# Four normalisations of a two-layer decoder trunk: identity products on TensorE, a PSUM bank per transposed chunk, first low parts on VectorE

## The diff under test

It changes five things around the normalisations.

- GpSimd no longer makes low parts. The first half of the mixer's weights gets its low part from VectorE in two pieces of 512 columns, one between the writing of `tok` and the first chunk of `xT`, one ahead of the low part of pair 2; the second half goes the ordinary way after the normalisation.
- Chunk m is transposed back into bank m and not m % 4, so that no transpose waits for a chunk to be read, and the mixer projection waits for chunks 0 and 1 only before it writes banks 0 and 1.
- The feed-forward layer waits for `x_low` pair by pair inside its first chunk; the first four chunks are taken out of the loop for this.
- ScalarE runs a root on one spare column, after the gates of each feed-forward layer and after the cross attention. ScalarE makes the high part of pair m // 2 right behind its own chunk m.
- TensorE multiplies the identity by itself (128 by 128, float32) 12 times ahead of the transposes back, after u = 0, 2 and 3, and 10 times behind them, after u = 0, 1, 2 and 3; the last normalisation of the second layer has neither. Nobody reads the results.

```diff
--- before.py
+++ after.py
@@ -266,7 +266,7 @@
         hi_x = signal("hi_x", 16, 4)
         lo_x = signal("lo_x", 16)
         hi_m = signal("hi_m", HALVES)
-        lo_m = signal("lo_m", HALVES - 2)
+        lo_m = signal("lo_m", HALVES - 1)
         lo_first = signal("lo_first", 2)
         hi_mem = signal("hi_mem", 2)
         lo_mem = signal("lo_mem", 2)
@@ -515,12 +515,6 @@
                 pos, index = 0, {"w16": 0, "w11": 0}
                 for name, count in (("w16", 22), ("w11", 16), ("w16", RING), ("w16", HEAD - RING), ("w16", XO - HEAD),
                                     ("w16", 4), ("w16", 22), ("w11", 16)):
-                    if pos == POS_MIX + RING:
-                        for q in range(2):
-                            pool.wait_ge(hi_m.sem, hi_m.upto(l, q + 1))
-                            nc.gpsimd.tensor_tensor(m_low[0][:, q, :], ring[:, POS_MIX % RING, 1024 * q:1024 * q + 1024],
-                                                    m_high[0][:, q, :].bitcast(F32), ALU.subtract)\
-                                .then_inc(lo_first.sem, 1)
                     if pos == POS_MIX + HEAD:
                         pool.wait_ge(o_psum.sem, o_psum.upto(l, after("win_dec", 3)))
                     elif pos == POS_MIX + XO:
@@ -584,22 +578,24 @@
 
                 def ffn_in(u):
 
-                    wait_apart(pe, "pe", lo_x.sem, lo_x.upto(l, 12 * u + 4))
-
                     def chunk(j, i):
                         pe.wait_ge(lo_w.sem, lo_w.upto(l, FFN_SLOTS * u + j + 1) + i)
 
                         pe.wait_ge(gate_done.sem, gate_done.upto(l, NF * u + j - 1) + i)
                         for half, done in ((0, a_psum), (1, w_used)):
                             for k in range(KD):
+                                if j + half == 0 and k % 2 == 0:
+                                    pe.wait_ge(lo_x.sem, lo_x.upto(l, 12 * u + k // 2 + 1))
                                 last = split_product(ps[:, 2 * (j % 2) + half, 0:T], j % 2, half * KD + k,
                                                      x_high[:, k, :], x_low[:, k, :], k == 0, k == KD - 1)
                             last.then_inc(done.sem, 1)
 
                     whole = NF // RING * RING
-                    with pe.Fori(0, whole // RING) as turn:
+                    for j in range(RING):
+                        chunk(j, 0)
+                    with pe.Fori(0, whole // RING - 1) as turn:
                         i = turn * RING
-                        for j in range(RING):
+                        for j in range(RING, 2 * RING):
                             chunk(j, i)
                     for j in range(whole, NF):
                         if l == 0 and u == 0 and j == whole:
@@ -636,10 +632,10 @@
 
                 def half_slot(q):
 
-                    if q < 2:
-                        pe.wait_ge(lo_first.sem, lo_first.upto(l, q + 1))
+                    if q == 0:
+                        pe.wait_ge(lo_first.sem, lo_first.upto(l, 1))
                     else:
-                        pe.wait_ge(lo_m.sem, lo_m.upto(l, q - 1))
+                        pe.wait_ge(lo_m.sem, lo_m.upto(l, q))
                     place = int(q >= H_XO)
                     return m_high[place][:, q % 2, :], m_low[place][:, q % 2, :]
 
@@ -651,11 +647,13 @@
                         free(m)
                         if m < 2 and x_at is not None:
                             x = x_dve if m else x_act
-                            pe.wait_ge(x.sem, x.upto(l, x_at))
+                            pe.wait_ge(x.sem, x.upto(l, x_at - 3))
                         for k in range(KD):
                             c = slice(k * P, (k + 1) * P)
                             if k == 4 and midway:
                                 midway(m)
+                            if k == 4 and q0 + m == 0:
+                                pe.wait_ge(lo_first.sem, lo_first.upto(l, 2))
                             if m == 0 and k % 2 == 0 and x_at is not None:
                                 pe.wait_ge(lo_x.sem, lo_x.upto(l, x_at + k // 2 + 1))
                             last = three(ps[:, m % 2, 0:n], wh[:, c], wl[:, c], high[:, k, :], low[:, k, :],
@@ -698,20 +696,28 @@
                         pass
                     back_to_tokens(u, KD - 1)
 
+                def stay_awake(n):
+
+                    for _ in range(n):
+                        mm(ps[:, 0, 0:P], ident[:], ident[:], start=True, stop=True)
+
                 def back_to_features(u):
 
+                    more = u < 3 or l < L - 1
+                    if u != 1 and more:
+                        stay_awake(12)
                     for m in range(KD):
                         if m in (0, 3, 4):
                             pe.wait_ge(norm_dve.sem, norm_dve.upto(l, 3 * u + (1, 0, 0, 2, 3)[m]))
                         if m in (0, 4):
                             pe.wait_ge(norm_act.sem, norm_act.upto(l, 2 * u + m // 4 + 1))
-                        if m >= 4:
-                            x = x_dve if m % 2 else x_act
-                            pe.wait_ge(x.sem, x.upto(l, 4 * u + m // 2 - 1))
                         for g in range(3):
                             w = min(P, T - P * g)
-                            last = tr(ps[:, m % 4, P * g:P * g + w], tok[0:w, g, P * m:P * m + P])
+                            last = tr(ps[:, m, P * g:P * g + w], tok[0:w, g, P * m:P * m + P])
                         last.then_inc(xt_psum.sem, 1)
+                    if more:
+                        pe.wait_ge(x_act.sem, x_act.upto(l, 4 * u + 1))
+                        stay_awake(10)
 
                 def projections():
                     def free(m):
@@ -1052,6 +1058,10 @@
                     fn(small[:, 4:8], small[:, 0:4], ACT.Exp).then_inc(set_act, 1)
                 act.wait_ge(cur_done.sem, cur_done.upto(l, 1))
 
+                def root_table():
+
+                    fn(small[:, 50:51], small[:, 49:50], ACT.Sqrt)
+
                 def ffn_gate(u):
                     def chunk(j, i):
                         act.wait_ge(a_psum.sem, a_psum.upto(l, NF * u + j + 1) + i)
@@ -1065,6 +1075,7 @@
                             chunk(j, i)
                     for j in range(whole, NF):
                         chunk(j, 0)
+                    root_table()
                     for s in range(NF + 2, FFN_SLOTS):
                         high_weights(u, s)
 
@@ -1110,11 +1121,9 @@
                         fill()
                     for m in range(0, KD, 2):
                         act.wait_ge(xt_psum.sem, xt_psum.upto(l, 8 * u + m + 1))
-                        fn(xT[:, m, :], ps[:, m % 4, 0:T], ACT.Identity, bias=cur[:, 64 + 8 * u + m:65 + 8 * u + m], scale=cur[:, 8 * u + m:8 * u + m + 1]
+                        fn(xT[:, m, :], ps[:, m, 0:T], ACT.Identity, bias=cur[:, 64 + 8 * u + m:65 + 8 * u + m], scale=cur[:, 8 * u + m:8 * u + m + 1]
                            ).then_inc(x_act.sem, 1)
-                        if m:
-                            high_x(u, m // 2 - 1)
-                    high_x(u, 3)
+                        high_x(u, m // 2)
 
                 def memory():
                     for m in range(KD):
@@ -1320,6 +1330,13 @@
                     dve.wait_ge(hi_m.sem, hi_m.upto(l, q + 1))
                     V.tensor_tensor(m_low[place][:, q % 2, :], ring[:, pos % RING, 1024 * (q % 2):1024 * (q % 2) + 1024],
                                     m_high[place][:, q % 2, :].bitcast(F32), ALU.subtract).then_inc(lo_m.sem, 1)
+
+                def low_first(part):
+
+                    c = slice(512 * part, 512 * part + 512)
+                    dve.wait_ge(hi_m.sem, hi_m.upto(l, 1))
+                    V.tensor_tensor(m_low[0][:, 0, c], ring[:, POS_MIX % RING, c], m_high[0][:, 0, c].bitcast(F32),
+                                    ALU.subtract).then_inc(lo_first.sem, 1)
 
                 def low_x(u, pair):
 
@@ -1393,7 +1410,7 @@
                         fill()
                     for m in range(1, KD, 2):
                         dve.wait_ge(xt_psum.sem, xt_psum.upto(l, 8 * u + m + 1))
-                        V.tensor_scalar(xT[:, m, :], ps[:, m % 4, 0:T], cur[:, 8 * u + m:8 * u + m + 1],
+                        V.tensor_scalar(xT[:, m, :], ps[:, m, 0:T], cur[:, 8 * u + m:8 * u + m + 1],
                                         cur[:, 64 + 8 * u + m:65 + 8 * u + m], ALU.mult, ALU.add).then_inc(x_dve.sem, 1)
                         if m > 1:
                             behind(u, m // 2 - 1)
@@ -1401,6 +1418,8 @@
 
                 def behind(u, pair):
 
+                    if u == 0 and pair == 2:
+                        low_first(1)
                     if u < 3:
                         low_x(u, pair)
 
@@ -1705,9 +1724,11 @@
                 if l == 0:
                     dve.wait_ge(const_in, 16 * len(CONSTS + LATE))
                 ready, after = ffn_out(0)
-                norm(0, 0.5, ready, None, after)
+                norm(0, 0.5, ready, lambda: low_first(0), after)
```

(4 more changed lines are left out.)

## What the kernel has to compute

```python
def layer_norm(x, g, b):
    mu = jnp.mean(x, -1, keepdims=True)
    var = jnp.mean(jnp.square(x - mu), -1, keepdims=True)
    return (x - mu) * lax.rsqrt(var + LN_EPS) * g + b

for l in range(DEPTH):                                   # DEPTH = 2, ALPHA = 2 ** 0.5
    x = layer_norm(ALPHA * x + 0.5 * swiglu(x, ffn1_in[l], ffn1_out[l]), ...)      # u = 0
    y = mixers(x @ w_in[l])                              # retention, window and differential attention
    x = layer_norm(ALPHA * x + y @ w_out[l], ...)                                  # u = 1
    x = layer_norm(ALPHA * x + cross_attention(x @ w_xq[l], memory) @ w_xo[l], ...)  # u = 2
    x = layer_norm(ALPHA * x + 0.5 * swiglu(x, ffn2_in[l], ffn2_out[l]), ...)      # u = 3
```

## The kernel as it stood

| | before |
|---|---|
| time, median of 3 runs (lowest, highest) | 1976.82 us (1971.92, 1978.83) |
| the profiled execution's own time | 1981.08 us |
| its span in the trace | 1979.4 us |
| TensorE matmuls busy | 1777.1 us (90%) |
| VectorE busy | 928.9 us (47%) |
| ScalarE busy | 664.5 us (34%) |
| GpSimd busy | 124.2 us (6%) |
| chain that ended last | TensorE 82%, VectorE 7%, DMA 5%, ScalarE 3% |
| granted TensorE clock, mean of the span | 0.93 |

### Profiler output for the unedited kernel

How to read it: one execution, slowest core, us unless ns; L and a number is a source line. 1 busy time by engine, 2 the same in 40 slices (tenths; PEclk the granted TensorE clock), 3 DMA queues, 4 the chain that set the end, 5 groups by cost and what they waited for, 6 DMA issues and landing times.

```text
span 1979.4 us, 29607 instructions
## 1 busy us (share of the span) xinstructions
PE 1777.1 (90%) x12182; PEld 1610.5 (81%) x12182; DVE 928.9 (47%) x1491; ACT 664.5 (34%) x907; POOL 124.2 (6%) x224
## 2 busy tenths in 40 slices
PE   7999989868889689999989999897788896899997
PEld 6999978646777479999989999775568784799997
DVE  5554354544644354553455544445445333555433
ACT  3332233333233233332243322423423332333323
POOL 0000110000000000000100001100000000000010
PEclk9999989897898989999989999898869988899998
DMA  7443454675253633444524434538743545244342
GB/s 233 150 152 123 143 196 149 220 289 227 106 170 118 259 113 107 148 142 132 171 87 148 148 117 160 192 110 300 268 187 115 176 151 215 85 149 148 129 141 76
DMA packets 62891, 319.28 MB, mean 161 GB/s; under 512 B 8922, under 2 KB 11354, under 8 KB 37706
## 3 DMA queue, kind: packets, MB, share of 16 engines
q0 software_dynamic: 31104, 205.53, 30.1%
q1 hardware_dynamic: 31690, 112.36, 15.2%
HBM read 307.08 MB, written 10.79 MB: 161 GB/s over the span
## 4 chain that ended last, share of the span: by engine, by line
PE 82%; DVE 7%; DMA 5%; ACT 3%; issue 1%; SPq 1%; DVEq 0%; ACTq 0%; POOLq 0%
PE ps L577 20%; PE ps L578 20%; PE ps L579 20%; PE ps L544 5%; PE ps L685 2%; PE ps L687 2%; PE ps L686 2%; DMA ring<-in_wkv 2%; DMA cache<-in_ckv 1%; PE ps L858 1%; SPq L428 1%; DVE bn L1362 1%; PE ps L885 1%; PE ps L683 1%; PE ps L682 1%
## 5 line engine op out<-in xcount | busy, mean ns | idle before, releaser
L577 PE MATMUL ps<-x_high,w_high 128*128 128x320 f32 x1408 | 439.4, 312 | 12.9 <-DVE w_low L1314 7.3
L578 PE MATMUL ps<-x_low,w_high 128*128 128x320 f32 x1408 | 438.4, 311 | 0.0
L579 PE MATMUL ps<-x_high,w_low 128*128 128x320 f32 x1408 | 438.0, 311 | 0.0
L1046 ACT ACTIVATE w_high<-ring 128x2048 fp32r<-128x2048 f32 (+1 forms) x152 | 256.6, 1690 | 478.7 <-PE ps L579 477.7
L1314 DVE TENSOR_TENSOR w_low<-ring,w_high 128x2048 fp32r<-128x2048 f32 (+1 forms) x152 | 305.6, 2011 | 146.5 <-ACT w_high L1046 146.2
L577 PEld LDWEIGHTS ps<-x_high,w_high 128*128 128x128 f32 x1408 | 267.3, 190 | 14.5 <-issue 12.1
L578 PEld LDWEIGHTS ps<-x_low,w_high 128*128 128x128 f32 x1408 | 267.3, 190 | 0.0
L579 PEld LDWEIGHTS ps<-x_high,w_low 128*128 128x128 f32 x1408 | 267.3, 190 | 0.0
L510 POOL DMA_DIRECT2D ring<-in_w x216 | 114.7, 531 | 1817.3 <-PE ps L579 1272.8
L577 PE MATMUL ps<-h_high,w_high 128*128 128x320 f32 x704 | 220.3, 313 | 6.1 <-DVE h_low L1342 6.1
L1321 DVE TENSOR_TENSOR m_low<-ring,m_high 128x1024 fp32r<-128x1024 f32 x108 | 132.3, 1225 | 184.3 <-ACT m_high L1090 184.1
(11 more groups left out here) (284 smaller groups left out, 2445.8 us busy)
## 6 DMA issues: line engine op xcount, KB each, us to landing
ring<-in_w POOLq DMA_DIRECT2D x152, 1024.0 KB, 5.1
ring<-in_w POOLq DMA_DIRECT2D x64, 704.0 KB, 4.3
cache<-in_dkv SPq DMA_DIRECT2D x64, 256.0 KB, 5.8
ring<-in_dkv SPq DMA_DIRECT2D x64, 256.0 KB, 4.2
cache<-in_ckv SPq DMA_DIRECT2D x8, 2048.0 KB, 10.9
ring<-in_ckv SPq DMA_DIRECT2D x8, 2048.0 KB, 7.8
cache<-in_wkv SPq DMA_DIRECT2D x8, 1536.0 KB, 9.0
ring<-in_wkv SPq DMA_DIRECT2D x8, 1536.0 KB, 8.4
```

Source lines behind the costliest of these rows:

```text
L577: mm(out, wh, xh, start=first, stop=False)
L578: mm(out, wh, xl, start=False, stop=False)
L579: return mm(out, wl, xh, start=False, stop=last)
L1046: fn(w_high[:, pos % 2, 0:n], ring[:, pos % RING, 0:n], ACT.Copy).then_inc(hi_w.sem, 1)
```

## Expected

TensorE was taken to bound the kernel, waiting at each normalisation. Gains of 24 us after u = 0 and u = 2, about 2 after u = 3 and between 1 lost and 1 won at u = 1 were put at 25: 1952 us, range 1940 to 1969.

## Measured

Run time stayed within half a per cent, down by 0.49%.

The changed kernel took 1963.71 us, median of 10 runs (1957.90 to 1972.57), against 1973.14 us for the kernel before, median of 10 (1971.62 to 1978.83): a ratio of 0.9951, 95% interval 0.9936 to 0.9967. It is 9.4 us faster; 1952 was forecast.

The account below looks back on a forecast made before the run.

Parts of the forecast that it names:

- Moving GpSimd's low parts away: Statistics chain of the normalisations: VectorE's small steps no longer slowed by GpSimd, about 2.6 us in each layer, 5 in all.
- the root's table load: ScalarE's root in the normalisation: its table was said to be loaded in time already, so loading it ahead gives nothing.
- The twelve products were to hold the clock: Ahead of the transposes back: 12 identity products fill most of TensorE's idle and hold the clock; transposes about 3.7 us.
- The step that failed: Behind the normalisations: transposes about 3.7 us plus ten products 2.1 us, next stage starting 5.8 us after the first transpose.
- the balance at u = 1: After u = 1, with no products ahead of its transposes: between 1 us lost and 1 won.
- After u = 0 and u = 2: Normalisations after u = 0 and u = 2: 6 us gained at each, in each layer, 24 us in all.
- After u = 3: Layer 0, after u = 3: about 2 us gained, since low parts of x and first weights still hold TensorE.
- strongest way to the other side: Clock falls despite the twelve; the ten cost 4.3 us at seven places, 30 us, ending near 1983 us; slower: chance 0.05.

## Afterwards

### Why the direction was right and the size wrong

The forecast was 25 us faster, 1952 us; it is 9.4 us, 1963.7, and 18 in a second comparison (the same kernel again, 4 runs, a ratio of 0.9905).

**The main cause of the measured gain** is the granted clock, held by the twelve identity products ahead of the transposes back. With the twelve and no product behind the transposes the kernel took 1944.9 us (0.9853 of the kernel before), with no identity product at all 1962.8 (0.9943): about 18 us. The twelve fill TensorE's wait for the statistics, so that its idle before the transposes is 1.1 us and not the 3.75 us that it is without them, and the clock stays at 1.00 (2.4 GHz) where it had fallen to 0.50 (1.2 GHz). The other parts of the change (low parts off GpSimd, banks, pairwise waits, root and high parts) bring 9 us by the stretches of the trace that the change touches, those around the normalisations, and 11 by the ratio 0.9943. **The ten products behind the transposes take back** about 10 us: with them left out and the twelve kept, these stretches were 10.5 us shorter, and the ratio to the kernel before 0.0052 lower, 10.3 us. 18 and 9 less 10 is the 17 us by which the changed kernel's stretches are shorter. All identity products together thus bring about 8 us, no more than the rest of the change.

Point by point:

- Moving GpSimd's low parts away was to return 2.6 us a layer, since they slow VectorE's small steps: right. The chain from the last residual step to `tok` went from 5.9 to 3.3 us. But with the low parts moved and nothing else changed the part gave 1.8 us in layer 1, since the root's table load, forecast to give nothing, then came to stand on the path for 0.8 us.
- The twelve products were to hold the clock: right in the first profile, where windows around the transposes have 1.00. In a second profile of the changed kernel it failed once, at u = 0 of layer 1: the transposes took 5.61 us and the ten behind them 4.48.
- **The step that failed is what the next stage waits for: the length of the transposes at full clock, and the ten products.** The prediction halved the transposes to 3.7 us, put the ten at 2.1 us each time, let the next stage start 5.8 us after the first transpose, and called the balance at u = 1 "between 1 lost and 1 won". Measured from start to start, the transposes take 4.55 us, the ten 2.26, and the stage starts 6.8 us after. Most of that microsecond, lost after each of four normalisations, is the transposes. At u = 1 nothing had held the clock, so that the ten took 4.0 us at half clock and delayed each layer by 2.3 us, 4.6 in all, where about nothing was forecast. Leaving them out there alone made the time 3.7 us shorter by medians, with intervals that overlap, and the stretch 2.3 us shorter in each layer.
- After u = 0 and u = 2, 6 us each time were forecast. The stretches gave 5.1 and 4.4 at u = 0 (the statistics included), 4.9 and 4.8 at u = 2: 19.2 us of 24. Nor were the ten needed there: with the twelve alone the first product starts right behind the transposes, at full clock, and the stretches fall by 1.5 to 2.0 us more.
- After u = 3, 2 us were forecast, and about 2.6 came (5.2 less the 2.6 of the next statistics).

The touched stretches thus sum to 17.2 us, of 25 forecast (the prediction's terms, 24 and 2 with nothing at u = 1, add up to 26). The way from there to 9.4 is not in these rows: between the two profiled executions the spans differ by 19.9 us. Stages that the change doesn't edit vary from one execution to the next. The mixer attention, from a wait of 2.88 us in the mixer projection to the retention's squares, took 171.8 to 183.3 us in eight profiles whatever the kernel, and the cross attention of the changed kernel 48.7 to 55.5. Such a spread can shift the median of a set by several microseconds, and the two comparisons, 0.9951 and 0.9905, have intervals that don't touch. Which of the two is nearer the lasting gain stays open; the 17.2 us of the touched stretches speak for the second.

The prediction's strongest way to the other side, that the clock falls in spite of the twelve and the ten run at half clock in seven places, did not come about, save in one place of one profile. (Its sum, 30 less 5, 12 and 6 above 1976.8, is nearer 1984 than 1983.) But ten products at half clock on the path did come, at u = 1, where it was given too little weight.

The Trainium skill, TensorE: Matmul & The Clock Gate, What's actually happening, says that half rate is the default state and that activity releases it. The traces agree: in the steady stretches the granted clock was 1.00 or 0.50, and it was 0.50 after 3.6 us of idle ahead of the transposes of u = 1 and 1.00 after 1.1 us of idle ahead of those of u = 2.

### What to carry to other kernels

Work that only keeps TensorE's clock up is worth its time where TensorE would have idled in any case, ahead of an operand that isn't there, and costs most of its length where the next work is ready (1.5 to 2.0 of 2.3 us here): price each such place by itself. The ten behind u = 3, where TensorE waits for low parts, were the only ones that earned anything, 1.2 us; a kernel with the twelve and these ten alone was not run. Where the clock has already fallen and useful products are ready, filler runs at half clock and displaces work that would have raised it just as well. A part that frees a chain can bring the next wait onto it, as the table load here, so a part measured alone can be worth less than in company.

### What was not expected of the hardware

- Transposes did not bring the clock back, products did. In the kernel before, TensorE transposed for 7.0 to 7.4 us at half clock and the clock rose only 3.4 us (610.31 to 613.67, u = 1), 3.6 us (746.50 to 750.13, u = 2) and 4.2 us (278.41 to 282.58, u = 0) after the first products behind them; with ten identity products behind the transposes it rose 3.9 us after the first of these. The Trainium skill, TensorE: Matmul & The Clock Gate, Part 4: PE-mode transpose, says that the full clock doesn't engage for transposes. No transposes back raised the clock in these traces, but a clock already up stayed up through nearly all of them: 24 took 4.63 us in a stretch whose granted clock was 1.00.
- A chunk's three transposes took 0.58 us at full clock (4.63 over eight) against 0.92 at half, a factor of 1.6 and not of 2; the prediction had reckoned with 0.46. Why it isn't 2 stays open.
- Waits for loads in the cross attention were followed by falls of very different length: by the windows some 3 us at half clock in most profiles, over ten in both stages of one, and none in others.
